# Routing to block 0: the last h2 ahead of the last logits, the list of rows in three pieces, an unread gather, block 0's rows in two halves

## The chip, the cores and the metric

One core of a Trainium2 chip runs the kernel. The metric is the device time of one execution in microseconds (us), lower is better.

## The reference

One encoder layer on 1024 tokens of width 1024, all in fp32: a modulation from a conditioning vector, a mixer with two convolution branches (most of the time up to 840 us, not touched here), and a mixture of experts with 32 experts. The part that matters is how tokens get to experts:

```python
lg = (xt @ w_rg) + b_rg                      # 4 groups, the best one is taken
g_idx = jnp.argmax(lg, axis=-1)
le = ((xt @ w_re) + b_re).reshape(n, N_GROUPS, EXPERTS_PER_GROUP)
le = jnp.take_along_axis(le, g_idx[:, None, None], axis=1)[:, 0]
top_l, top_i = lax.top_k(le, TOP_K)          # two experts of the group for each token
...
padded = ((counts + BLOCK_ROWS - 1) // BLOCK_ROWS) * BLOCK_ROWS
...
tok_buf = jnp.zeros((n_rows,), jnp.int32).at[dest].set(t_sorted)   # which token is in which row
xb = xt[tok_buf].reshape(n_blocks, BLOCK_ROWS, d)                  # blocks of 128 rows, one expert each
...
return (jax.nn.silu(xblk @ w_gate[e]) * (xblk @ w_up[e])) @ w_down[e]
```

The 2048 pairs of token and expert are sorted by expert into blocks of 128 rows. Each block goes through its expert's gate, up and down products, and the results are added to the residual. A last RMSNorm follows.

## The kernel before

The program is written by hand for five engines, with semaphores between them; what stands earlier in an engine's list is done earlier, and there is no scheduler. fp32 products are made of three passes over split operands (hi x hi, hi x lo, lo x hi): ACT rounds an operand to its `_hi` part, DVE subtracts to get `_lo`, TensorE (PE in the profile) does the passes.

**End of the mixer (up to about 945 us).** The output projection runs over 8 tiles of 128 tokens. For tile i, DVE makes the new residual (L1492, L1495), ACT its sum of squares (L960) and DVE `msq` (L1122); ACT takes the root (`take_root`), DVE makes `rstd` with a Newton step (L1127 to L1130, in `rms`) and h2, the normed rows (L1508, L1511). TensorE transposes the residual and multiplies it with the router's weights; DVE brings the result to `logits` (`logits_evac`, L1403). For the last two tiles this product is L1954, from transposed copies that ACT makes (`x1T_copy`, L942 and L944). POOL stores h2 in DRAM, as `d_h2`.

**Routing (945 to 971 us).** DVE picks groups and experts, TensorE counts and ranks the pairs; DVE then forms each pair's place, its block and its row (L1545 to L1554), and one-hot rows `oh_r` (L1558). The weights of the pairs, `w_tok`, are L1539 and L1540. The list of the tokens of blocks 0 and 1 comes early: TensorE multiplies one-hots (L2034, `tokens_of_first`), DVE makes `idx_0` from it (L1566, L1567), and POOL gathers the rows of h2 (L714). The whole list, for all blocks, needs 16 products (`rows_of_blocks`, L2042, each of which shows as two matmuls in the profile). 5 of them (`ROWS_FIRST`) stand ahead of the transposes of block 0's rows (L2062) and 11 behind. DVE turns them into `idx_all` (L1614, L1615), which POOL's later gathers read (`gather`, L704 and L706). `filler` (L1980) are matmuls whose results nobody reads. `tab` (L1573 to L1580) holds the blocks' experts and the loop's bounds.

**Expert blocks (from 971 us).** A weight operation, `gate_up(q, par, b)`, is a quarter of the gate and up products of block b: 12 matmuls with the weight chunk q and the rows' columns 2q and 2q + 1. `down` is the second product. The first blocks are laid out ahead of the loop. DVE's list there is `gu_split(0)`, `x_lo` (L1594, the low part of block 0's transposed rows), L1614, L1615, then `gu_split(1)` to `gu_split(3)`; SP loads the next expert's chunk q into the place of chunk q as soon as DVE has split it (`sp.wait_ge(gu_lo, q + 1)`). On TensorE the loop's turn for block 1 starts with the transposes of block 2's rows, which POOL has gathered through `idx_all`:

```python
pe.wait_ge(xg_full[1 - par], quad * 32 + (32 + s // 2 * 16))
pe.wait_ge(xTlo, b + 1)
rows_transpose(1 - par)
```

Of the kernel before, what the change touches and what calls it, by code (L numbers as in the profile page):

```python
# [26 lines left out]
F32 = mybir.dt.float32  # L27
# [45 lines left out]
def encoder_block(nc, x, c, w_ada, b_ada, g_norm1, w_in, conv_a, w_a_out, conv_b, b_conv_b, ln_g, ln_b,  # L73
# [15 lines left out]
    FILL_LIST, ROWS_FIRST = 5, 5  # L89
# [3 lines left out]
    with ExitStack() as ctx:  # L93
# [230 lines left out]
        s_nb, s_start, s_pend, s_cmp, s_tabp = sem("blocks_ready"), sem("starts_ps"), sem("ends_ps"), sem("ends_cmp"), sem("tab_ps")  # L324
# [280 lines left out]
        def _(pool):  # L605
# [80 lines left out]
            for i in range(NT):  # L686
# [3 lines left out]
                pool.dma_start(d_h2[i * P:(i + 1) * P, :], h2[:, i % 2, :]).then_inc(sp_h2, 16)  # L690
                pool.wait_ge(sp_x1, 16 * (i + 1))
# [83 lines left out]
        def _(act):  # L775
# [178 lines left out]
            for i in range(NT):  # L954
# [5 lines left out]
                a.activation(junk3[:], tile(M_XR + i), ACT.Square, accum_out=ss[:, i:i + 1]).then_inc(s_ss3, 1)  # L960
                if i == NT - 1:
                    x1T_copy(i)
                take_root(1, i)
                if i >= 1 and i < NT - 1:
# [43 lines left out]
            x_hi(0, 1)  # L1008
# [73 lines left out]
        def _(dve):  # L1082
# [35 lines left out]
            def rms(stage, i, logits_of=None):  # L1118
# [5 lines left out]
                if logits_of is not None:  # L1124
                    logits_evac(logits_of)
# [356 lines left out]
            for i in range(NT):  # L1482
# [20 lines left out]
                step(rms(1, i, NT - 2 if i == NT - 1 else None))  # L1503
# [11 lines left out]
                if i >= 1 and i <= N_LOW:  # L1515
                    x1T_lo(i - 1)
            logits_evac(NT - 1)
# [21 lines left out]
            step(v.tensor_tensor(w_tok[:, 0, :], row(6), row(1), ALU.mult))  # L1539
            step(v.tensor_tensor(w_tok[:, 1, :], w_tok[:, 0, :], row(5), ALU.mult))  # L1540

# [22 lines left out]
            dve.sem_inc(s_cmp, 1)  # L1564
# [7 lines left out]
            dve.wait_ge(s_tabp, 1)  # L1572
# [39 lines left out]
            x_lo(0, 1)  # L1612
# [3 lines left out]
            for q in range(1, 4):  # L1616
                gu_split(q, q + 1)
# [76 lines left out]
            dve.wait_ge(zx_full, 32)  # L1694
# [20 lines left out]
        def _(pe):  # L1715
# [337 lines left out]
            pe.wait_ge(s_cmp, 1)  # L2053
# [40 lines left out]
            rows_transpose(0)  # L2094
            rows_of_blocks(ROWS_FIRST, 2 * NT).then_inc(s_inv, 1)
            pe.wait_ge(xTlo, 1)
            for q in range(2):
                gate_up(q, 0, 0)
            pe.wait_ge(s_bcev, 4)
# [53 lines left out]
            pe.wait_ge(zx_full, 32)  # L2153
# [35 lines left out]
```

## Time and profile before

| | us |
|---|---|
| median of 3 runs (lowest, highest) | 1585.43 (1585.13, 1585.46) |
| the profiled execution's own time | 1586.02 |
| its span in the profile, first to last instruction | 1584.4 |
| PE busy / DVE busy / ACT busy / POOL busy | 1547.0 / 1306.1 / 679.4 / 305.7 |

The chain of waits is followed back from the last instruction to what released it at each step; here it is 90% PE, 4% DVE and 3% DMA. In the page's 40 slices of 39.6 us each, PE is busy for nine tenths or more in nearly all. A profile's rows give the start of an instruction or of a run of equal ones, its length, and in brackets how long the engine had stood before it and what released it.

### The profile page before, as it was taken

Reading aid. Unit: us, or ns where it says so; the run is one execution under the profiler, and the core shown is the slowest. Engines: PE = TensorE matmul, PEld = TensorE weight load, DVE = VectorE, ACT = ScalarE, POOL = GpSimd, SP = SyncE. Lnnn points to the kernel's source line nnn. Section 1 sums busy time; section 2 is a strip of 40 time slices with the busy share of each in tenths; the row PEclk is TensorE's granted clock in tenths of the full one; section 3 lists DMA queues with packets and bytes.
Section 4 is the critical chain, followed back from the end, with each engine's and each line's share of the span. In section 5 each row is a group of like instructions: output and inputs, shape, how many; then the busy total and the mean of one; then the engine's idle time right before and its main releaser. Section 6 shows DMA issues by size and latency. Waiting matters only on the chain.

```text
span 1584.4 us, 21209 instructions
## 1 busy us (share of the span) xinstructions
PE 1547.0 (98%) x7118; PEld 1267.0 (80%) x7118; DVE 1306.1 (82%) x1103; ACT 679.4 (43%) x580; POOL 305.7 (19%) x225
## 2 busy tenths in 40 slices
PE   8999999999999999999999999999999999999994
PEld 4788888888888888878888887888888888888882
DVE  5696969797978797798547578999999999999986
ACT  6501111111111011334213126777777777777764
POOL 2000000000000010000001003453344334433431
PEclk9999999999999999999999999999999999999997
DMA  9342323232323231744554337999999999999976
GB/s 359 97 120 69 117 91 108 93 114 72 119 66 119 66 120 54 239 130 132 178 175 157 125 141 285 408 389 398 389 372 376 389 382 394 383 392 394 381 274 239
DMA packets 167951, 352.61 MB, mean 223 GB/s; under 512 B 17479, under 2 KB 91239, under 8 KB 167907
## 3 DMA queue, kind: packets, MB, share of 16 engines
q1 hardware_dynamic: 150836, 309.57, 53.0%
q0 software_dynamic: 16992, 42.32, 8.8%
q8 instruction: 25, 0.41, 0.1%
q10 hardware_dynamic: 81, 0.17, 0.0%
q14 instruction: 17, 0.14, 0.0%
HBM read 324.90 MB, written 46.67 MB: 235 GB/s over the span
## 4 chain that ended last, share of the span: by engine, by line
PE 90%; DVE 4%; DMA 3%; issue 1%; ACT 1%; SPq 0%; DVEq 0%; POOLq 0%; POOL 0%; ACTq 0%
PE ps L1720 28%; PE ps L1722 28%; PE ps L1721 28%; PE ps L2062 2%; DMA xn<-in_x_dram 1%; PE ps L2067 1%; DMA w_raw<-in_w_in_dram 1%; DVE e_lo L1586 1%; DVE f_o L1684 0%; DVE s L1350 0%; PE ps L1926 0%; DMA e_raw<-in_w_up_dram 0%; PE ps L1849 0%; PE ps L1855 0%; PE ps L1980 0%
## 5 line engine op out<-in xcount | busy, mean ns | idle before, releaser
L1720 PE MATMUL ps<-A_hi,w_hi 128*128 128x512 f32 x1024 | 400.0, 391 | 2.0 <-DVE A_lo L1198 1.5
L1722 PE MATMUL ps<-A_hi,w_lo 128*128 128x512 f32 x1024 | 398.4, 389 | 0.0
L1721 PE MATMUL ps<-A_lo,w_hi 128*128 128x512 f32 x1024 | 398.4, 389 | 0.0
L1586 DVE TENSOR_TENSOR e_lo<-e_raw,e_hi 128x2048 fp32r<-128x2048 f32 x132 | 301.6, 2291 | 19.7 <-ACT e_hi L981 19.4
L1278 DVE SCALAR_TENSOR_TENSOR conv_acc_b<-glu,colc,conv_acc_b 128x1024 f32<-128x1024 f32 x232 | 298.0, 1285 | 10.2 <-DVE rows L1261 0.6
L981 ACT CAST e_hi<-e_raw 128x2048 fp32r<-128x2048 f32 x132 | 252.3, 1914 | 41.9 <-PE ps L1722 37.8
L1720 PEld LDWEIGHTS ps<-A_hi,w_hi 128*128 128x128 f32 x1024 | 192.2, 188 | 44.4 <-issue 3.6
L1721 PEld LDWEIGHTS ps<-A_lo,w_hi 128*128 128x128 f32 x1024 | 192.2, 188 | 40.4 <-issue 0.7
L1722 PEld LDWEIGHTS ps<-A_hi,w_lo 128*128 128x128 f32 x1024 | 192.2, 188 | 40.0
L1720 PE MATMUL ps<-e_hi,xT_hi 128*128 128x512 f32 x528 | 211.9, 401 | 0.0
L1722 PE MATMUL ps<-e_hi,xT_lo 128*128 128x512 f32 x528 | 206.2, 391 | 0.0
L1721 PE MATMUL ps<-e_lo,xT_hi 128*128 128x512 f32 x528 | 205.8, 390 | 0.0
L1590 DVE TENSOR_TENSOR e_lo<-e_raw,e_hi 128x2048 fp32r<-128x2048 f32 x64 | 146.1, 2285 | 0.0
L710 POOL DMA_INDIRECT d_x<-y_sb,s_idx x31 | 85.9, 2771 | 298.8 <-DVE y_sb L1609 268.8
L826 ACT CAST w_hi<-w_raw 128x1024 fp32r<-128x1024 f32 x72 | 73.7, 1047 | 156.7 <-PE ps L1722 153.8
L1115 DVE TENSOR_TENSOR w_lo<-w_raw,w_hi 128x1024 fp32r<-128x1024 f32 x72 | 88.1, 1223 | 60.7 <-ACT w_hi L826 57.5
L987 ACT CAST e_hi<-e_raw 128x2048 fp32r<-128x2048 f32 x64 | 122.4, 1914 | 35.0 <-PE ps L1722 34.2
L1722 PEld LDWEIGHTS ps<-e_hi,xT_lo 128*128 128x128 f32 x528 | 99.1, 188 | 21.7
L1720 PEld LDWEIGHTS ps<-e_hi,xT_hi 128*128 128x128 f32 x528 | 99.3, 188 | 19.0 <-DVE e_lo L1586 0.2
L1721 PEld LDWEIGHTS ps<-e_lo,xT_hi 128*128 128x128 f32 x528 | 99.3, 188 | 18.6
L1720 PE MATMUL ps<-e_hi,hT_hi 128*128 128x512 f32 x264 | 103.0, 390 | 2.8 <-DVE hT_lo L1603 2.8
L1722 PE MATMUL ps<-e_hi,hT_lo 128*128 128x512 f32 x264 | 102.8, 389 | 0.0
(341 smaller groups left out, 1964.2 us busy)
## 6 DMA issues: line engine op xcount, KB each, us to landing
e_raw<-in_w_gate_dram SPq DMA_DIRECT2D x132, 512.0 KB, 5.7
e_raw<-in_w_up_dram SPq DMA_DIRECT2D x132, 512.0 KB, 7.3
e_raw<-in_w_down_dram SPq DMA_DIRECT2D x66, 1024.0 KB, 7.9
w_raw<-in_w_in_dram SPq DMA_DIRECT2D x56, 512.0 KB, 4.3
stream<-in_w_ada_dram SPq DMA_DIRECT2D x36, 512.0 KB, 5.6
xn<-in_x_dram SPq DMA_DIRECT2D x8, 512.0 KB, 10.9
ada_a<-in_w_ada_dram SPq DMA_DIRECT2D x8, 512.0 KB, 10.0
d_short<-conv_acc_a POOLq DMA_DIRECT2D x8, 512.0 KB, 4.0
```

What stands on the lines that cost most here:

```text
L710: g.indirect_dma_start(d_x1, bass.IndirectOffsetOnAxis(ap=idx_ap, axis=0), rows_ap, None, bounds_check=S - 1, oob_is_err=False, compute_op ...
L826: a.copy(w_hi[:, slot, :], w_raw[:, slot, :]).then_inc(w_hi_done, 1)
L981: a.copy(e_hi[:, q, :], e_raw[:, q, :]).then_inc(gu_hi, 1)
L987: a.copy(e_hi[:, 4 + q, :], e_raw[:, 4 + q, :]).then_inc(d_hi, 1)
L1115: v.tensor_tensor(w_lo[:, slot, :], w_raw[:, slot, :], w_hi[:, slot, :].bitcast(F32), ALU.subtract).then_inc(w_lo_done, 1)
L1278: lstep(v.scalar_tensor_tensor(conv_acc_b[:], glu[:, t:t + S], w, conv_acc_b[:], ALU.mult, ALU.add))
L1586: v.tensor_tensor(e_lo[:, q, :], e_raw[:, q, :], e_hi[:, q, :].bitcast(F32), ALU.subtract).then_inc(gu_lo, 1)
L1590: v.tensor_tensor(e_lo[:, 4 + q, :], e_raw[:, 4 + q, :], e_hi[:, 4 + q, :].bitcast(F32), ALU.subtract).then_inc(d_lo, 1)
L1720: t.matmul(dst, st_hi, mv_hi, start=first, stop=False)
L1721: t.matmul(dst, st_hi, mv_lo, start=False, stop=False)
L1722: return t.matmul(dst, st_lo, mv_hi, start=False, stop=last)
L2062: last = t.transpose(ps[:, bank, k * P:(k + 1) * P], xg[:, slot, first:first + P], ident[:])
```

## The change

- ACT takes the root of the last tile ahead of the copy `x1T_last`, and DVE finishes the last tile's rstd and h2 before it brings the logits of tiles 6 and 7 in.
- The two operations of `w_tok` move behind the comparison that makes `cmp_b`, ahead of the wait for L2034's product.
- POOL gathers 128 rows of x, at indices 0, into the buffer of block 1's rows as soon as the last h2 has been sent to DRAM. Nothing reads them; the real gather of block 1 waits for it.
- Block 0's transposed rows are rounded (ACT) and subtracted (DVE) in two halves of 512 columns, with a semaphore of their own; the first two weight operations need only the first half.
- The whole list is made in three pieces: 5 products ahead of the transposes as before, 6 behind them, and 5 behind the first two weight operations. On DVE `no_row` and `idx_all` stand behind `gu_split(2)` instead of ahead of `gu_split(1)`.

```diff
@@ POOL, in the loop over tiles, i == 7
                 pool.dma_start(d_h2[i * P:(i + 1) * P, :], h2[:, i % 2, :]).then_inc(sp_h2, 16)
+                if i == NT - 1:
+                    step(g.memset(g_idx[:], 0))
+                    g.indirect_dma_start(xg[:, 1, :], None, x, bass.IndirectOffsetOnAxis(ap=g_idx[:, 1:2], axis=0),
+                                         bounds_check=S - 1, oob_is_err=False).then_inc(zx_full, 16)
@@ POOL, gathers of blocks 0 and 1
             for slot in range(2):
+                if slot == 1:
+                    pool.wait_ge(zx_full, 16)
@@ ACT
+                take_root(1, i)
                 if i == NT - 1:
                     x1T_copy(i)
-                take_root(1, i)
-                if i >= 1 and i < NT - 1:
+                elif i >= 1:
                     x1T_copy(i - 1)
...
-            x_hi(0, 1)
+            act.wait_ge(s_rows0, 1)
+            a.copy(xT_hi[:, 0, 0:H], ps[:, 2, 0:H]).then_inc(s_rows0, 1)
+            act.wait_ge(t_done, 1)
+            a.copy(xT_hi[:, 0, H:], ps[:, 2, H:]).then_inc(xThi, 1)
@@ DVE, rms and the loop over tiles
-                if logits_of is not None:
-                    logits_evac(logits_of)
...
-                step(rms(1, i, NT - 2 if i == NT - 1 else None))
+                step(rms(1, i))
...
+            logits_evac(NT - 2)
             logits_evac(NT - 1)
@@ DVE, routing
-            step(v.tensor_tensor(w_tok[:, 0, :], row(6), row(1), ALU.mult))
-            step(v.tensor_tensor(w_tok[:, 1, :], w_tok[:, 0, :], row(5), ALU.mult))
...
-            dve.sem_inc(s_cmp, 1)
+            dve.sem_inc(s_tabp, 1)
+            step(v.tensor_tensor(w_tok[:, 0, :], row(6), row(1), ALU.mult))
+            step(v.tensor_tensor(w_tok[:, 1, :], w_tok[:, 0, :], row(5), ALU.mult))
             dve.wait_ge(s_inv, 1)
@@ DVE, first blocks
             gu_split(0, 1)
-            x_lo(0, 1)
+            dve.wait_ge(s_rows0, 2)
+            v.tensor_tensor(xT_lo[:, 0, 0:H], ps[:, 2, 0:H], xT_hi[:, 0, 0:H].bitcast(F32), ALU.subtract).then_inc(s_rows0, 1)
+            gu_split(1, 2)
+            dve.wait_ge(xThi, 1)
+            v.tensor_tensor(xT_lo[:, 0, H:], ps[:, 2, H:], xT_hi[:, 0, H:].bitcast(F32), ALU.subtract).then_inc(xTlo, 1)
+            gu_split(2, 3)
             dve.wait_ge(s_inv, 2)
...
-            for q in range(1, 4):
-                gu_split(q, q + 1)
+            gu_split(3, 4)
@@ TensorE
-            rows_transpose(0)
-            rows_of_blocks(ROWS_FIRST, 2 * NT).then_inc(s_inv, 1)
-            pe.wait_ge(xTlo, 1)
+            for k in range(KT):
+                first = k % 2 * H + k // 2 * P
+                last = t.transpose(ps[:, 2, k * P:(k + 1) * P], xg[:, 0, first:first + P], ident[:])
+                if k == KT // 2 - 1:
+                    last.then_inc(s_rows0, 1)
+            last.then_inc(t_done, 1)
+            rows_of_blocks(ROWS_FIRST, ROWS_SECOND)
+            pe.wait_ge(s_rows0, 3)
             for q in range(2):
                 gate_up(q, 0, 0)
+            rows_of_blocks(ROWS_SECOND, 2 * NT).then_inc(s_inv, 1)
+            pe.wait_ge(xTlo, 1)
```

Two places of the engines' lists, written out. First TensorE, from the second part of the list's first piece to the first weight operation; `inv_b` and `oh_r` are the list's operands, `xg` the gathered rows. Before:

```order
L2042 MATMUL ps<-inv_b,oh_r 128x96 [waits one_hot_rows]
L2042 MATMUL ps<-inv_b,oh_r 128x96 x4
L2062 MATMUL ps<-ident,xg 128x128 [waits xg_full0,tab_ready]
L2062 MATMUL ps<-ident,xg 128x128 x7
L2042 MATMUL ps<-inv_b,oh_r 128x96 x11
L1720 MATMUL ps<-e_hi,xT_hi 128x512 [waits gu_lo,xT_lo_done]
L1721 MATMUL ps<-e_lo,xT_hi 128x512
```

With the change (its lines are some 11 to 45 further down in the file):

```order
L2053 MATMUL ps<-inv_b,oh_r 128x96 [waits one_hot_rows]
L2053 MATMUL ps<-inv_b,oh_r 128x96 x4
L2107 MATMUL ps<-ident,xg 128x128 [waits xg_full0,tab_ready]
L2107 MATMUL ps<-ident,xg 128x128 x7
L2053 MATMUL ps<-inv_b,oh_r 128x96 x6
L1731 MATMUL ps<-e_hi,xT_hi 128x512 [waits gu_lo,first_rows_half]
```

and behind the 24 matmuls of the first two weight operations:

```order
L1733 MATMUL ps<-e_hi,xT_lo 128x512
L1731 MATMUL ps<-e_hi,xT_hi 128x512
L1732 MATMUL ps<-e_lo,xT_hi 128x512
L1733 MATMUL ps<-e_hi,xT_lo 128x512
L2053 MATMUL ps<-inv_b,oh_r 128x96 x5
L2119 TENSOR_LOAD tab [waits tab_ready,rows_act,xT_lo_done]
```

11 products stood between the transposes and the first weight operation, and now 6; the other 5 have moved behind two weight operations, and the first of those waits for half of block 0's rows only.

Second DVE, from the last step of `tab` through the first weight splits (`e_lo`); `xT_lo` is the low part of block 0's rows, `no_row` and `idx_all` are made from the list. Before:

```order
L1580 TENSOR_SCALAR tab<-par_f 1x1 [waits dve_step]
L1586 TENSOR_TENSOR e_lo<-e_raw,e_hi 128x2048 [waits gu_hi]
L1594 TENSOR_TENSOR xT_lo<-ps,xT_hi 128x1024 [waits xT_hi_done]
L1614 TENSOR_SCALAR no_row<-ps 128x48 [waits inverse_ps]
L1615 SCALAR_TENSOR_TENSOR idx_all<-ps,no_row 128x48 [waits dve_step]
L1586 TENSOR_TENSOR e_lo<-e_raw,e_hi 128x2048 [waits gu_hi] x3
```

With the change:

```order
L1587 TENSOR_SCALAR tab<-par_f 1x1 [waits dve_step]
L1593 TENSOR_TENSOR e_lo<-e_raw,e_hi 128x2048 [waits gu_hi]
L1620 TENSOR_TENSOR xT_lo<-ps,xT_hi 128x512 [waits first_rows_half]
L1593 TENSOR_TENSOR e_lo<-e_raw,e_hi 128x2048 [waits gu_hi]
L1623 TENSOR_TENSOR xT_lo<-ps,xT_hi 128x512 [waits xT_hi_done]
L1593 TENSOR_TENSOR e_lo<-e_raw,e_hi 128x2048 [waits gu_hi]
L1626 TENSOR_SCALAR no_row<-ps 128x48 [waits inverse_ps]
L1627 SCALAR_TENSOR_TENSOR idx_all<-ps,no_row 128x48 [waits dve_step]
L1593 TENSOR_TENSOR e_lo<-e_raw,e_hi 128x2048 [waits gu_hi]
```

`xT_lo` has become two rows of 512 columns, and two more weight splits now stand ahead of `no_row`, the row that waits for the list (`inverse_ps`).

## Rows read from the trace of the kernel before

**Rows 1.** timeline of PE; columns: start, length (us), engine, line, operation, [idle before <- releaser]

```profile
983.84 1.09 PE L2062 MATMUL ps<-ident,xg 128*128 128x128 f32 x8 [1.01 <-DVE xT_lo L1594]
...
997.38 0.49 PE L1720 MATMUL ps<-e_hi,hT_hi 128*128 128x512 f32 x1 [1.02 <-DVE hT_lo L1603]
```

**Rows 2.** timeline of DVE, 965 to 998 us, same columns

```profile
965.71 2.29 DVE L1586 TENSOR_TENSOR e_lo<-e_raw,e_hi 128x2048 fp32r<-128x2048 f32 x1 [0.17 <-issue]
969.38 1.23 DVE L1594 TENSOR_TENSOR xT_lo<-ps,xT_hi 128x1024 fp32r<-128x1024 f32 x1 [1.39 <-ACT xT_hi L991]
970.77 0.21 DVE L1614 TENSOR_SCALAR no_row<-ps 128x48 f32<-128x48 f32 x1 [0.16 <-PE ps L2042]
...
971.14 11.27 DVE L1586 TENSOR_TENSOR e_lo<-e_raw,e_hi 128x2048 fp32r<-128x2048 f32 x5
...
996.57 0.68 DVE L1603 TENSOR_TENSOR hT_lo<-ps,hT_hi 128x512 fp32r<-128x512 f32 x1
```

**Rows 3.** timeline of DVE, 929 to 947 us

```profile
929.79 0.16 DVE L1127 RECIPROCAL rstd<-root 128x1 f32<-128x1 f32 x1 [0.34 <-ACT root L779]
...
942.59 0.15 DVE L1122 TENSOR_SCALAR msq<-ss 128x1 f32<-128x1 f32 x1 [1.26 <-ACT junk L960]
944.15 0.26 DVE L1403 SCALAR_TENSOR_TENSOR logits<-ps,rstd,cst 128x36 f32<-128x36 f32 x1 [1.40 <-PE ps L1954]
944.32 0.15 DVE L1127 RECIPROCAL rstd<-root 128x1 f32<-128x1 f32 x1
...
945.15 1.28 DVE L1508 SCALAR_TENSOR_TENSOR h<-stream,rstd,rows 128x1024 f32<-128x1024 f32 x1
946.35 0.25 DVE L1403 SCALAR_TENSOR_TENSOR logits<-ps,rstd,cst 128x36 f32<-128x36 f32 x1
```

**Rows 4.** timeline of ACT, the copy of the last tile

```profile
942.46 1.00 ACT L942 COPY x1T_last<-ps 128x1024 f32<-128x1024 f32 x1
```

**Rows 5.** timeline of PE, the last router product

```profile
943.86 1.95 PE L1954 MATMUL ps<-w_r,x1T_last 128*128 128x36 f32 x16
```

**Rows 6.** timeline of DVE, 954 to 961 us

```profile
954.45 0.17 DVE L1539 TENSOR_TENSOR w_tok<-gsm 128x8 f32<-128x8 f32 x1
...
960.93 0.16 DVE L1566 TENSOR_SCALAR no_row<-ps 128x2 f32<-128x2 f32 x1 [0.66 <-PE ps L2034]
```

**Rows 7.** timeline of PE, 958 to 977 us

```profile
958.62 2.27 PE L2034 MATMUL ps<-inv,oh_r 128*128 128x2 f32 x16 [1.82 <-DVE oh_r L1558]
...
961.07 4.64 PE L1980 MATMUL ps<-rows,ones 128*128 128x256 f32 x10
...
967.26 1.04 PE L2062 MATMUL ps<-ident,xg 128*128 128x128 f32 x8
968.14 2.59 PE L2042 MATMUL ps<-inv_b,oh_r 128*128 128x96 f32 x22
970.66 0.50 PE L1720 MATMUL ps<-e_hi,xT_hi 128*128 128x512 f32 x1
...
976.33 1.03 PE L2062 MATMUL ps<-ident,xg 128*128 128x128 f32 x8
```

**Rows 8.** busy time by stretch (PE, PEld, DVE, ACT, POOL), granted clock, DMA share, GB/s

```profile
961.00:965.00 4.00, 4.00 (x11) 3.20 (x10) 3.65 (x9) 1.14 (x2) 2.45 (x2) 0.50 0.06 13
```

**Rows 9.** timeline of POOL, 962 to 975 us

```profile
962.25 1.86 POOL L714 DMA_INDIRECT xg<-d_h,idx  x1 [2.29 <-DVE idx L1567]
964.41 1.02 POOL L714 DMA_INDIRECT xg<-d_h,idx  x1 [0.30 <-issue]
971.28 2.18 POOL L704 COPY g_idx<-idx_all 128x1 int32<-128x1 int32 x1 [5.85 <-DVE idx_all L1615]
974.32 2.20 POOL L706 DMA_INDIRECT xg<-d_h,g_idx  x1 [0.85 <-POOL g_idx L704]
```

**Rows 10.** source line L706, all gathers through g_idx in the expert loop

```profile
DMA to landing us min/median/max: 4.3/6.9/10.8
```

**Rows 11.** DMA issues of 970 to 975 us: count, us to landing

```profile
xg<-d_h,g_idx POOLq DMA_INDIRECT x1, 7.0
```

More of the change, by code:

```diff
@@ L88, in encoder_block @@
     N_FIRST = 2
-    FILL_LIST, ROWS_FIRST = 5, 5
+    FILL_LIST, ROWS_FIRST, ROWS_SECOND = 5, 5, 11
     NR = NG + NE
@@ L323, in encoder_block @@
         s_e = sem("exp_in")
-        s_nb, s_start, s_pend, s_cmp, s_tabp = sem("blocks_ready"), sem("starts_ps"), sem("ends_ps"), sem("ends_cmp"), sem("tab_ps")
+        s_nb, s_start, s_pend, s_tabp, s_rows0 = sem("blocks_ready"), sem("starts_ps"), sem("ends_ps"), sem("ends_cmp_then_tab_ps"), sem("first_rows_half")
         s_ohr, s_inv = sem("one_hot_rows"), sem("inverse_ps")
@@ L1115, in split, with rms @@
                 v.tensor_tensor(w_lo[:, slot, :], w_raw[:, slot, :], w_hi[:, slot, :].bitcast(F32), ALU.subtract).then_inc(w_lo_done, 1)
-            def rms(stage, i, logits_of=None):
+            def rms(stage, i):
                 n = stage * NT + i + 1
@@ L1571, in _ @@
             dve.sem_inc(s_ohr, 1)
-            dve.wait_ge(s_tabp, 1)
+            dve.wait_ge(s_tabp, 2)
             step(v.tensor_scalar(tab[:, 0:NBLK], ps[0:1, 2, 0:NBLK], float(NE - 1), None, ALU.min))
@@ L1693, in _ @@
                 tile_out(i, 0)
-            dve.wait_ge(zx_full, 32)
+            dve.wait_ge(zx_full, 48)
             dve.wait_ge(y_ev, n_before + CREDIT_Y)
@@ L2052, in _ @@
             last.then_inc(s_inv, 1)
-            pe.wait_ge(s_cmp, 1)
+            pe.wait_ge(s_tabp, 1)
             t.matmul(ps[0:1, 2, 0:NBLK + 1], ones[0:NE, 0:1], cmp_b[:], start=True, stop=True).then_inc(s_tabp, 1)
@@ L2152, in _ @@
                 down(q, n_before * 2 + (q + 1), 1, 0)
-            pe.wait_ge(zx_full, 32)
+            pe.wait_ge(zx_full, 48)
             for h in range(2):
```

## The prediction

> **What bounds the kernel now.** I read the page's chain of waits first: nine tenths of the span is TensorE, so the question is only where TensorE waits. In the page's slices PE is busy for nine tenths or more all through the expert blocks, which cost the same however early they begin. So I looked for the last two waits of TensorE ahead of that stretch, in the timeline of PE [rows 1]. At 983.84 it had stood 1.01 us for DVE's xT_lo, at 997.38 it had stood 1.02 us for DVE's hT_lo. After 997.38 there is no other: **what moves the start at 997.38 moves the end, one for one, and nothing else in this stretch does.**
>
> Next I followed DVE back from hT_lo [rows 2]. From no_row at 970.77 the rows join without a hole: idx_all, five weight splits in 11.27 us (2.25 us each, from one start to the next), and on to hT_lo at 996.57. The last holes lie ahead of it: 1.39 us for ACT's xT_hi and 0.16 us for the matmuls of L2042, the list of all blocks' rows. So the fill of the expert loop is bound by DVE from 970.77 on, and it began when TensorE had finished the list. TensorE itself had 1.0 us to spare.
>
> **The change part by part.** *Last h2 first.* Before, DVE took msq of tile 7 at 942.59, then waited for the logits of tile 6 until 944.15, and only then rstd (944.32), h2 (945.15) and the logits of tile 7 (946.35) [rows 3]. In tile 6, where nothing stood between, the reciprocal (929.79) started 0.34 us after the end of msq, which takes 0.15: 0.49 us from start to start [rows 3]. The same here gives 943.08, h2 at 943.08 + 0.83 = 943.91, and DVE free at 945.11. The price: ACT's copy of x1T_last, which started at 942.46 [rows 4], now stands behind the root, about 0.4 us later, so it ends near 943.9, and the last router matmuls begin at about 943.95 instead of 943.86 [rows 5]. For tile 6 the same 16 matmuls gave DVE its data 2.0 us after their start (my estimate from their 1.95 us and the hand-over), so the logits of tile 7 come at 945.95 instead of 946.35: **0.40 us gained**; the matmuls, not h2, are then last.
>
> *w_tok later.* Two operations of 0.17 us [rows 6], with their hand-overs 0.4 us, leave the chain ahead of the places and go into the hole of 0.66 us in which DVE waits for the matmuls of L2034 [rows 6]. They are hidden as long as that hole is over 0.4 us; nothing in the change shortens it. **0.40 us gained**, 0.80 in all.
>
> *TensorE up to the gather.* The matmuls of L2034 start 0.8 us earlier (957.82 for 958.62), and so do the fillers (961.07) and the transposes of block 0's rows (967.26, now 966.46) [rows 7]. These were behind the fillers, not behind the gather: TensorE had no wait there. Of 961 to 965 the granted clock was 0.50, the lower level of 1.2 GHz [rows 8]; it had fallen after 1.82 us of standing and 2.27 us of two-column matmuls. I take it that it falls again; the other case is a rival.
>
> *The unread gather.* The gather of block 0 took 1.86 us on POOL, that of block 1 behind it 1.02 [rows 9]. At most 0.84 us of that is first use, and since TensorE was late rather than the rows, it is worth nothing here. Its own transfer of 512 KB lies behind the h2 store in the same queue, while POOL only waits for that store. I cost it at nothing; without this cover the real gather would come 1 to 2 us later and eat the 0.8 us.
>
> *Rows in halves, list in three pieces.* After the eight transposes (0.88 us) only 6 of the 11 pairs of list matmuls stand ahead of the first weight operation: 2.52 us x 6/11 = 1.37 [rows 7]. It starts at 966.46 + 0.88 + 1.37 = 968.71 instead of 970.66, **1.95 us earlier**. The first half of the rows is ready by then: four transposes to 966.9, ACT's half copy to about 967.7 (half of the whole one and a start), DVE's half subtract of 0.7 us (as hT_lo, the same size, 0.68 [rows 2]) to 968.5. DVE's first weight split, now 964.91 to 967.16 (965.71 less 0.8, plus 2.25), is in time too.
>
> But the list is finished later. Two weight operations took 970.66 to 976.33, 5.67 us [rows 7]: 968.71 + 5.67 = 974.38, plus the other 5 pairs, 1.15, gives 975.53, and DVE's no_row at 975.64, against 970.77: **4.87 us later**. On DVE, no_row now stands behind three weight splits instead of one. They and the two halves are done at 968.5 + 2.25 + 0.65 + 2.25 = 973.6. DVE then stands for 2.0 us, and behind that wait are idx_all, the fourth weight split and the whole fill. The pair of no_row and idx_all takes 0.37 (970.77 to 971.14), the split 2.25: 975.64 + 0.37 + 2.25 = 978.26. Before it was 971.14 + 3 x 2.25 = 977.89. **So 0.37 us are lost on DVE**, in spite of the 1.95 us on TensorE; with no hole behind, hT_lo and TensorE's start at 997.38 move by +0.37.
>
> *Who else waits for the list.* POOL's copy for the third gather (block 2's rows) waits for idx_all: 971.28, the gather at 974.32 [rows 9]. With 4.87 us added, it is issued at 979.19. From issue to landing this line takes 4.3 us at least, and this gather took 7.0 [rows 10, 11]: 983.5 to 986.2. TensorE asks for the rows where it took them at 983.84 (now 984.21, behind xT_lo). With the 1.02 us to spare behind it, the end moves by arrival - 983.84 - 1.02: nothing more than the 0.37 at 4.3 us, +1.33 at 7.0. The loads of the weights that share the engines are as dense as before; I take 6.2 us, near the upper end: 985.39, so +0.53.
>
> The profiled run took 1586.02 us (span 1584.4, 1.6 around it), 0.6 above the median of 1585.43; I apply the difference to the median: 1585.43 + 0.53 = **1586.0 us**, with +0.37 to +1.33 for this case alone.
>
> **The rivals.** *The clock doesn't fall.* TensorE now stands 0.7 to 0.8 us less ahead of L2034. If the level stays at 2.4 GHz, the fillers take 2.3 us instead of 4.64 [rows 7]. Then DVE's first split (967.16) and the half subtract behind it decide: weight operation at 967.9, no_row at 974.83, 0.81 us earlier than above. That is -0.44 to +0.5, or 1585.0 to 1585.9. For it: the stretch is shorter; against it: its largest part, the two-column matmuls, is unchanged.
>
> *The early start on TensorE reaches the end.* If DVE were not the bound, -1.95 us would come out: 1583.5. It needs the wait for the list on DVE to vanish, that is, the list to be done by 973.6, 1.9 us sooner than I work out. Against it: the rows of DVE without a hole.
>
> *A second fall of the clock (slower).* TensorE ends block 0's gate_up at about 982.1 (975.53 + 0.88 + 5.67) and then stands until 984.2, or until the gather lands, up to 986.2: 2.1 to 4.1 us, where it stood 1.01. It decides from a landing of about 985.5 on. Before, the lower level held through the whole of 961 to 965 [rows 8], and half the work is done in such a stretch: 2 us lost in those 4, and something at either side of them. With +2 to +3.5 on top of the forecast the time is 1588.0 to 1589.5. The Trainium skill, "TensorE: Matmul & The Clock Gate", Part 1, says that the throttled state is the default and that only activity releases it; by this rule the longer gap is a danger. The trace agrees at one place, ahead of the stretch of [rows 8]; the gaps of [rows 1] show nothing of it.
>
> *The unread gather delays the real one* (queue or POOL), 1 to 2 us behind 966.5: then the 0.8 us and part of the 1.95 are gone, +1 to +2.5, about 1587.2.
>
> **How the numbers follow.** The forecast 45%, clock stays 28%, early start reaches the end 10%, second fall 9%, delayed gather 8%. The forecast is 1586.0. For 8 in 10 I leave out the second fall and half of the early start: 1584.2 to 1588.0. A measurement of this kernel tells 0.2% from no change, 3.2 us: below 1582.3 lies next to nothing of these cases (3%), above 1588.6 most of the second fall and a tail of the late gather (8%), between them 89%.
>
> **What would show it.** In the changed profile: h2 of tile 7 near 943.9; transposes of block 0 near 966.5; the first weight operation near 968.7; a hole of about 2 us on DVE ahead of no_row, which comes near 975.6; the fourth split ending near 978.3; block 2's gather issued near 979 and the transposes that wait for it at 984 to 985.5; the first down product near 998. It is wrong if DVE has no hole there, if the granted clock is at its upper level through the fillers, or if the first down product starts before 996.

## The result, and the profile after

| us | before | changed |
|---|---|---|
| median of the executions (lowest, highest) | 1585.47 (1584.62, 1588.58), 22 runs | 1588.07 (1586.65, 1592.67), 22 runs |
| profiled execution's own time / its span | 1586.02 / 1584.4 | 1587.28 / 1585.6 |
| first product of `down` on TensorE | 997.38 | 999.29 |

The ratio is 1.0014, 95% interval [1.0008, 1.0019]: slower, by less than the 0.2% named as what can be told from no change. The median is 0.07 above the upper end of the range and 2.1 above the forecast. Taken as a ratio it is 2.2 us on the 1585.43 that the forecast started from, 1587.65; that and the profiled execution lie inside. (Of an experiment below, e_front_only, one execution in 12 took 2248.03 us at a mean granted clock of 0.651; it stands in that run's median and in no ratio.)

Times of the two traces are compared after a shift. The last tile's second residual operation on DVE starts at 940.59 and not, as before, at 939.94: the changed execution was 0.65 late before it reached any edit. I take 0.65 off each time of after when I set it beside one of before. All experiments' traces are treated in the same way, from that same operation.

First the timeline of DVE in the changed kernel (start, length, line, operation, wait and releaser), which answers to [rows 2, 3, 6]; `...` stands for rows left out, here and in all fences:

```profile
940.59 1.23 DVE L1502 TENSOR_TENSOR stream<-s,stream 128x1024 f32<-128x1024 f32 x1
...
944.57 1.28 DVE L1515 SCALAR_TENSOR_TENSOR h<-stream,rstd,rows 128x1024 f32<-128x1024 f32 x1
945.77 0.25 DVE L1410 SCALAR_TENSOR_TENSOR logits<-ps,rstd,cst 128x36 f32<-128x36 f32 x1
946.60 0.26 DVE L1410 SCALAR_TENSOR_TENSOR logits<-ps,rstd,cst 128x36 f32<-128x36 f32 x1 [0.57 <-PE ps L1965]
...
960.48 0.17 DVE L1571 TENSOR_TENSOR w_tok<-w_tok,gsm 128x8 f32<-128x8 f32 x1
960.68 0.16 DVE L1573 TENSOR_SCALAR no_row<-ps 128x2 f32<-128x2 f32 x1
...
965.46 2.29 DVE L1593 TENSOR_TENSOR e_lo<-e_raw,e_hi 128x2048 fp32r<-128x2048 f32 x1 [0.17 <-issue]
967.67 0.68 DVE L1620 TENSOR_TENSOR xT_lo<-ps,xT_hi 128x512 fp32r<-128x512 f32 x1
...
975.27 0.21 DVE L1626 TENSOR_SCALAR no_row<-ps 128x48 f32<-128x48 f32 x1 [1.92 <-PE ps L2053]
975.51 0.21 DVE L1627 SCALAR_TENSOR_TENSOR idx_all<-ps,no_row 128x48 int32<-128x48 f32 x1
975.64 6.69 DVE L1593 TENSOR_TENSOR e_lo<-e_raw,e_hi 128x2048 fp32r<-128x2048 f32 x3
...
996.36 0.68 DVE L1610 TENSOR_TENSOR hT_lo<-ps,hT_hi 128x512 fp32r<-128x512 f32 x1
```

The front edits are there: the last logits stand at 946.60 with a wait for the matmuls, and `w_tok` fills the hole ahead of `no_row`. The 1.39 us in which DVE stood for xT_hi are gone, and 1.92 us ahead of `no_row` have come instead. TensorE in the changed kernel, for [rows 1, 7]:

```profile
958.48 1.95 PE L2045 MATMUL ps<-inv,oh_r 128*128 128x2 f32 x16 [1.42 <-DVE oh_r L1563]
960.36 0.24 PE L2065 MATMUL ps<-cmp_b,ones 32*1 32x49 f32 x2
960.53 2.43 PE L1991 MATMUL ps<-rows,ones 128*128 128x256 f32 x10
964.00 1.35 PE L2053 MATMUL ps<-inv_b,oh_r 128*128 128x96 f32 x10 [1.05 <-DVEq L1578]
965.77 1.07 PE L2107 MATMUL ps<-ident,xg 128*128 128x128 f32 x8 [0.42 <-DMA xg<-d_h,idx]
...
968.41 0.50 PE L1731 MATMUL ps<-e_hi,xT_hi 128*128 128x512 f32 x1 [0.26 <-DVE xT_lo L1620]
...
973.98 1.25 PE L2053 MATMUL ps<-inv_b,oh_r 128*128 128x96 f32 x10
...
985.36 1.49 PE L2073 MATMUL ps<-ident,xg 128*128 128x128 f32 x8 [3.76 <-DMA xg<-d_h,g_idx]
...
999.29 0.39 PE L1731 MATMUL ps<-e_hi,hT_hi 128*128 128x512 f32 x1
```

At 985.36 TensorE had stood 3.76 us, where it stood 1.01, and the releaser is now block 2's gather and not DVE. At 999.29 it waits for nobody: it is late itself. POOL in the changed kernel, for [rows 9]:

```profile
962.06 1.74 POOL L720 DMA_INDIRECT xg<-d_h,idx  x1 [0.79 <-POOL idx_all L703]
...
975.78 2.18 POOL L708 COPY g_idx<-idx_all 128x1 int32<-128x1 int32 x1 [10.68 <-DVE idx_all L1627]
978.82 2.19 POOL L710 DMA_INDIRECT xg<-d_h,g_idx  x1 [0.85 <-POOL g_idx L708]
```

And busy time by stretch (PE, PEld, DVE, ACT, POOL), granted clock, DMA share, GB/s, for [rows 8]:

```profile
961.00:965.00 4.00, 2.95 (x19) 2.37 (x18) 3.61 (x10) 1.40 (x2) 2.74 (x3) 1.00 0.32 119
...
982.00:986.00 4.00, 0.65 (x6) 0.65 (x7) 3.96 (x5) 3.49 (x3) 1.40 (x2) 0.99 1.02 387
986.00:990.00 4.00, 4.00 (x15) 3.29 (x14) 4.00 (x3) 3.15 (x3) 2.24 (x2) 0.59 1.00 393
990.00:994.00 4.00, 4.00 (x21) 3.35 (x20) 4.00 (x3) 1.92 (x1) 3.14 (x2) 1.00 1.02 406
```

The clock stayed at 2.4 GHz through the fillers, where it had been at 1.2 in the trace of before, and it fell behind the new stand: 0.59 between 986 and 990, with 15 matmuls counted where the next four us have 21. TensorE needs 13.93 us from the transposes at 985.36 to 999.29. Before, the same work took 13.54, of which 1.02 was a wait.

Last, TensorE's wait for the last expert's `down` and its last products, first before and then in the changed kernel:

```profile
1553.65 0.49 PE L1720 MATMUL ps<-e_hi,hT_hi 128*128 128x512 f32 x1 [1.77 <-DVE hT_lo L1603]
1560.94 1.88 PE L2159 MATMUL ps<-y_prev,same_token 128*128 128x512 f32 x4
```

```profile
1555.44 0.49 PE L1731 MATMUL ps<-e_hi,hT_hi 128*128 128x512 f32 x1 [1.74 <-DVE hT_lo L1610]
1562.72 1.88 PE L2177 MATMUL ps<-y_prev,same_token 128*128 128x512 f32 x4
```

### The profile page after: what moved, and what is told of

It is laid out like the page before. It is cut to its first block, busy times and chain, and to the rows that moved or that the text cites. A ratio compares the mean times of both kernels' runs of the same rounds, so it can differ in the third digit from the quotient of the medians.

```text
span 1585.6 us, 21215 instructions
## 1 busy us (share of the span) xinstructions
PE 1544.8 (97%) x7118; PEld 1265.8 (80%) x7118; DVE 1306.5 (82%) x1104; ACT 680.0 (43%) x581; POOL 302.1 (19%) x227
## 4 chain that ended last, share of the span: by engine, by line
PE 90%; DVE 4%; DMA 3%; issue 1%; ACT 1%; POOL 0%; SPq 0%; DVEq 0%; POOLq 0%; ACTq 0%
PE ps L1731 29%; PE ps L1733 29%; PE ps L1732 29%; PE ps L2073 2%; DMA xn<-in_x_dram 1%; PE ps L2078 1%; DMA w_raw<-in_w_in_dram 1%; DVE f_o L1695 0%; DVE s L1357 0%; PE ps L1937 0%; DMA xg<-d_h,g_idx 0%; PE ps L1860 0%; PE ps L1866 0%; ACT B_hi L902 0%; DVE B_lo L1323 0%
```

## The experiments

Three theories stood at the start. **Theory 1**: block 2's rows are late, since the list is; TensorE stands for them and its clock falls. **Theory 2**: DVE's hole ahead of `no_row` is what costs. **Theory 3**: the unread gather delays something. All runs in one table; "before" is the kernel before on the same chip. Each interval reaches 0.0009 either way, which is 1.4 us, so a difference of two medians of less than that is weak. The fourth column is the time from the start of `stream` on DVE to the first product of `down` on TensorE, the difference of two starts in the trace (57.44 before, 58.70 in the changed kernel).

| run | median (before) | ratio [95%] | to `down` | stand ahead of block 2's transposes, releaser | clock right behind it |
|---|---|---|---|---|---|
| a_list_ahead | 1585.87 (1586.17) | 1.0000 [0.9991, 1.0009] | 59.97 | 2.72, gather | full |
| b_third_gather_direct | 1586.46 (1586.17) | 1.0004 [0.9995, 1.0013] | 56.57 | 2.22, xT_lo | full |
| c_gap_filled (5) | 1587.60 (1586.17) | 1.0008 [0.9999, 1.0017] | 59.37 | 2.23, gather | half |
| d_no_unread | 1589.14 (1586.17) | 1.0018 [1.0009, 1.0027] | 58.26 | 3.26, gather | half |
| e_front_only | 1585.14 (1585.96) | 0.9994 [0.9985, 1.0003] | 55.74 | 1.10, xT_lo | full |
| f_pieces_only | 1589.54 (1585.96) | 1.0020 [1.0011, 1.0029] | 60.26 | 3.83, gather | half |
| c2_gap_filled_8 | 1587.12 (1585.96) | 1.0011 [1.0003, 1.0020] | 58.47 | 1.66, gather | full |
| g_list_ahead_idx_early | 1583.69 (1585.96) | 0.9986 [0.9978, 0.9995] | 54.56 | 0.62, xT_lo | full |
| after_again | 1588.29 (1586.00) | 1.0018 [1.0009, 1.0028] | 58.16 | 3.27, gather | half |
| c3_gap_filled_8_again | 1588.29 (1586.00) | 1.0018 [1.0009, 1.0027] | 58.61 | 1.79, gather | full |
| h_all_direct | 1583.67 (1586.00) | 0.9989 [0.9980, 0.9998] | 54.56 | 1.04, xT_lo | full |
| j_list_ahead_no_unread | 1584.04 (1586.00) | 0.9986 [0.9977, 0.9996] | 54.67 | 0.45, xT_lo | full |

**The third gather without its copy (b_third_gather_direct).** POOL alone is changed, and only for block 2's gather: its offsets are read from `idx_all` itself.

```diff
+            def gather_known(slot, blk):
+                pool.sem_inc(p_copy, 1)
+                g.indirect_dma_start(xg[:, slot, :], None, d_h2, bass.IndirectOffsetOnAxis(ap=idx_all[:, blk:blk + 1], axis=0),
+                                     bounds_check=S - 1, oob_is_err=False).then_inc(xg_full[slot], 16)
...
-            gather(0, 2, 3)
+            gather_known(0, 2)
```

> The only edit is on POOL: the gather of block 2's rows reads its index column from idx_all itself, without the copy of 2.2 us and the hand-over of 0.85 us. Late rows: it is issued near 975.8 instead of 978.8 and lands near 982.4, ahead of xT_lo at 983.7; TensorE's stand falls from 3.8 to about 2.1 us, the clock stays up, the down product starts near 997.2 behind hT_lo: 2 to 3 us under the changed kernel, 1585 to 1586. DVE's hole: nothing on DVE or TensorE's lists has changed, so 1588 as before. Unread gather: 1588.

DVE keeps its hole of 1.92 us. POOL issues the gather 2.2 us sooner (I had expected 3.0; the time from idx_all to the gather fell by the copy alone), and TensorE's two waits are those of the kernel before again, 2.22 and 0.83 us where they were 1.01 and 1.02 (timelines of POOL and PE, and one stretch, in three fences):

```profile
976.62 2.20 POOL L709 DMA_INDIRECT xg<-d_h,idx_all  x1 [11.50 <-PE ps L2079]
```

```profile
983.84 1.09 PE L2079 MATMUL ps<-ident,xg 128*128 128x128 f32 x8 [2.22 <-DVE xT_lo L1607]
997.19 0.49 PE L1737 MATMUL ps<-e_hi,hT_hi 128*128 128x512 f32 x1 [0.83 <-DVE hT_lo L1616]
```

```profile
986.00:990.00 4.00, 4.00 (x19) 3.31 (x18) 4.00 (x3) 4.00 (x3) 3.18 (x2) 1.00 1.02 407
```

The time is 0.3 over before, where the changed kernel is 2.6 and 2.3 over it (first result, after_again). So by the medians the late rows, with what follows from them, are 2.0 to 2.3 us of the result (resampling the listed times of both kernels puts this between 0.7 and 3.6); theory 2 can't explain those, since its hole is untouched here.

**The list ahead again (a_list_ahead).**

```diff
-            rows_of_blocks(ROWS_FIRST, ROWS_SECOND)
+            rows_of_blocks(ROWS_FIRST, 2 * NT).then_inc(s_inv, 1)
             pe.wait_ge(s_rows0, 3)
             for q in range(2):
                 gate_up(q, 0, 0)
-            rows_of_blocks(ROWS_SECOND, 2 * NT).then_inc(s_inv, 1)
```

> Late rows (theory 1: the end is set by block 2's rows, gathered through idx_all, which waits for the list's last piece behind two weight operations; TensorE's long stand then lowers its clock on top): with the whole list ahead of the weight operations idx_all comes at about 973.7 instead of 975.5 on the changed kernel's scale, the gather lands about 1.8 us sooner, the stand of 3.8 us shrinks to about 1 us, no fall of the clock: 2 to 3 us under the changed kernel, 1585 or somewhat less. DVE's hole (theory 2: the 1.92 us in which DVE waits for the list make hT_lo late, and that alone sets the start of the down product): the hole goes, 1.9 us under the changed kernel, the wait ahead of the down product is for hT_lo. Unread gather (theory 3: its transfer holds up the stores and gathers behind it): no change, 1588.

DVE's hole is gone, but `no_row` still stands behind the third weight split, and in the profiled execution the rows were late again (timelines of DVE and PE):

```profile
968.93 2.29 DVE L1593 TENSOR_TENSOR e_lo<-e_raw,e_hi 128x2048 fp32r<-128x2048 f32 x1 [0.17 <-issue]
...
977.13 0.20 DVE L1626 TENSOR_SCALAR no_row<-ps 128x48 f32<-128x48 f32 x1
977.36 0.21 DVE L1627 SCALAR_TENSOR_TENSOR idx_all<-ps,no_row 128x48 int32<-128x48 f32 x1
```

```profile
988.28 1.09 PE L2073 MATMUL ps<-ident,xg 128*128 128x128 f32 x8 [2.72 <-DMA xg<-d_h,g_idx]
```

That execution, the slowest of the 11, had lost time further up: its clock was at half in 946 to 950 and in 964 to 968. The 11 times reach from 1583.42 to 1588.87, with a median that equals before's. Both theories had expected some 2 us of gain here, so this time doesn't tell them apart. What it shows is where the list is late. From the start of DVE's first weight split to the start of idx_all it is 10.05 us in the changed kernel (975.51 - 965.46), 8.43 here (977.36 - 968.93), 5.25 in g below (971.18 - 965.93) and 5.30 before. So of the 4.8 us, the list's place on TensorE is 1.6 and its place on DVE 3.2.

**Without the unread gather (d_no_unread).** The edit takes out the gather at indices 0 and its waits:

```diff
-                if i == NT - 1:
-                    step(g.memset(g_idx[:], 0))
-                    g.indirect_dma_start(xg[:, 1, :], None, x, bass.IndirectOffsetOnAxis(ap=g_idx[:, 1:2], axis=0),
-                                         bounds_check=S - 1, oob_is_err=False).then_inc(zx_full, 16)
...
-                if slot == 1:
-                    pool.wait_ge(zx_full, 16)
...
```

> The changed kernel without the unread gather. Late rows and DVE's hole: block 0's transposes start at most 0.4 us sooner (they waited 0.42 us for the gather) and the first real gather is at most 0.1 to 0.8 us longer on POOL; neither reaches the end: 1588 within 0.5. Unread gather: the h2 store lands 0.6 us sooner and the gathers behind it too: about 0.5 to 2 us under the changed kernel.

Timeline of PE:

```profile
984.83 1.76 PE L2067 MATMUL ps<-ident,xg 128*128 128x128 f32 x8 [3.26 <-DMA xg<-d_h,g_idx]
```

Block 0's gather took 1.85 us on POOL and block 1's 1.02. Behind the unread one block 0's took 1.74 in the first profile of the changed kernel and 1.03 in the second (after_again), and block 1's 1.00. The stand and the fall of the clock are there without it, and the time is 3.0 over before, not less than the changed kernel's. Theory 3 is gone, and the unread gather is worth 0.1 to 0.8 us on an engine that was not the last.

**Fillers in the gap (c_gap_filled with 5, c2_gap_filled_8, c3_gap_filled_8_again).** Ahead of TensorE's wait for block 2's rows stand 5 or 8 unread matmuls:

```diff
+            for _ in range(8):
+                t.matmul(ps[:, 3, 0:2 * P], ones[:], rows[:, GT1, 0:2 * P], start=True, stop=True)
```

> Five filler products of 256 columns (about 2.5 us) stand on TensorE between block 0's last weight operation and the wait for block 2's rows. Late rows with the clock: the rows still land near 985.3, but the clock doesn't fall behind the stand, which cost 1.8 us in the profiled execution (3.65 us at the lower level): 1 to 2 us under the changed kernel, about 1586.5, and a narrower spread. If the clock matters nothing: 1588, or later by what the fillers stick out. DVE's hole and unread gather: 1588.

> The changed kernel with eight unread matmuls of 256 columns on TensorE behind the second pair of weight operations, ahead of its wait for the third gather's rows. Left as it is: the rows' lateness. They run from about 981.6 to 985.3 (0.45 us each at the full clock, by the 0.49 us that the fillers in front of the list take), so that TensorE does no long standing ahead of the rows of block 2. Theory 1a (of what the changed kernel loses at this place, about half is the clock, which falls to 1.2 GHz in the stand of 3.8 us and gives 3.65 us at half speed): the clock stays at 1.00 behind 985.4, and the time is 1 to 1.8 us under the changed kernel's, near before's plus 0.5. Theory 1b (it is the lateness alone): no difference to the changed kernel, or up to 0.4 slower by the last filler's overhang.

> The changed kernel with eight unread matmuls ahead of TensorE's wait for the third gather's rows, once more, beside the changed kernel itself. By the profiles, from the transposes of block 2's rows to the first down product it is 12.35 us at the full clock and 13.93 where the clock fell. Theory 1a (the clock is 1.6 us of the loss): the clock stays at full behind the transposes again, and the time is 0.8 to 1.6 us under the changed kernel's. Theory 1b (lateness alone): the same as the changed kernel, or up to 0.4 over it.

With 5 a stand of 2.23 us was left, and the clock fell again; in b it had held behind one of 2.22, so the length of the stand does not decide alone. The median with 5 is 1.4 over before, where the changed kernel's is 2.3 and 2.6 over it, although in the profile the clock fell. With 8 it held, in both profiles. This is c2_gap_filled_8, its timeline of PE and one stretch:

```profile
986.80 1.09 PE L2073 MATMUL ps<-ident,xg 128*128 128x128 f32 x8 [1.66 <-DMA xg<-d_h,g_idx]
...
999.15 0.39 PE L1731 MATMUL ps<-e_hi,hT_hi 128*128 128x512 f32 x1
```

```profile
986.00:990.00 4.00, 3.20 (x18) 2.81 (x19) 4.00 (x3) 4.00 (x4) 1.20 (x2) 1.00 1.01 410
```

From the transposes to the first `down` it is 12.35 us here, and 12.36 in c3; where the clock fell it is 13.93 (changed kernel), 13.98 (d) and 13.94 (c): **the fall costs 1.6 us**. The times do not settle what it is worth in the end. c2 lies 1.2 over before, where the changed kernel lies 2.3 and 2.6 over it, as theory 1a had it; c3, the same kernel, is at 1588.29 beside 1588.29 of the changed kernel on the same chip, as theory 1b had it. In the two profiles TensorE had the rows 7.9 and 8.0 us after the start of the gather (978.90 and 978.94), against 6.5 and 6.05 in the two of the changed kernel, which eats what the clock gave back. Why they landed later, and whether they do so in all executions, these runs don't tell. The price of the fall is read from the traces, and no timed run shows it by itself.

**The front edits alone (e_front_only).** The kernel before with the hunks of the change for h2 and `w_tok`, and nothing else:

```diff
...
-                step(rms(1, i, NT - 2 if i == NT - 1 else None))
+                step(rms(1, i))
...
+            logits_evac(NT - 2)
             logits_evac(NT - 1)
...
             dve.sem_inc(s_cmp, 1)
+            step(v.tensor_tensor(w_tok[:, 0, :], row(6), row(1), ALU.mult))
+            step(v.tensor_tensor(w_tok[:, 1, :], w_tok[:, 0, :], row(5), ALU.mult))
             dve.wait_ge(s_inv, 1)
```

> The kernel before with two of the changes alone: the last h2 ahead of the last logits, and w_tok behind the comparison. No halves, no list in three pieces, no unread gather. Theory 1 (what costs time in the changed kernel is the late list, by which the third gather's rows land after TensorE asks for them): nothing of that is here, so the 0.8 us of these two edits should come through: TensorE at the list's end, DVE's no_row, xT_lo and hT_lo all about 0.8 us sooner than in the kernel before (seen from the start of the last tile's residual), the third gather landing at about 977 to 979, ahead of xT_lo; about 0.8 us less than before, 0.3 to 1.2. A rival, that the two edits themselves bring nothing (TensorE's fillers and the clock eat it): same as before within 0.2. Theory 3, that these edits bring a stand of TensorE of their own (matmuls of the first blocks' tokens earlier, the clock falling at another place): 0.5 to 1.5 us over before.

Timeline of DVE:

```profile
965.79 2.29 DVE L1584 TENSOR_TENSOR e_lo<-e_raw,e_hi 128x2048 fp32r<-128x2048 f32 x1 [0.17 <-issue]
968.43 1.22 DVE L1592 TENSOR_TENSOR xT_lo<-ps,xT_hi 128x1024 fp32r<-128x1024 f32 x1 [0.35 <-ACT xT_hi L991]
```

0.82 less in the medians; the interval just includes no change. In the trace hT_lo starts 54.92 after `stream` (995.83 - 940.91), before 56.63 (996.57 - 939.94): 1.71 sooner. 0.89 of them are there at the first weight split (24.88 for 25.77), which is what the front edits bring; the other 0.82 come behind it, where the clock did not fall at the fillers and DVE stood 0.35 for xT_hi and not 1.39.

**The halves and pieces alone (f_pieces_only).** The kernel before with the hunks for the halves, the list in three pieces and DVE's new order; no h2 first, no `w_tok`, no unread gather. Against the changed kernel, its DVE and POOL read:

```diff
-                step(rms(1, i))
+                step(rms(1, i, NT - 2 if i == NT - 1 else None))
...
-            logits_evac(NT - 2)
...
-                if slot == 1:
-                    pool.wait_ge(zx_full, 16)
...
```

> The kernel before with the halves of block 0's rows, the list in three pieces and DVE's new order alone; not the last h2 first, not w_tok later, no unread gather. Theory 1 (late rows of block 2 and a fall of TensorE's clock in the stand for them): the list, the third gather and its landing are as late against DVE's first weight split as in the changed kernel, TensorE stands 3 to 4 us for the gather and its clock falls to half behind that; the 0.8 us of the other edits are missing, so 2.5 to 3.5 us over before, and as much or up to 0.8 over the changed kernel. Theory 2 (DVE's hole of 1.9 us ahead of no_row costs): hT_lo is late by 0.4 and TensorE waits for it: 0.3 to 0.6 us over before.

Timeline of PE and one stretch:

```profile
986.81 1.40 PE L2068 MATMUL ps<-ident,xg 128*128 128x128 f32 x8 [3.83 <-DMA xg<-d_h,g_idx]
```

```profile
986.00:990.00 4.00, 3.19 (x13) 2.81 (x14) 4.00 (x3) 4.00 (x4) 1.72 (x1) 0.68 1.02 416
```

3.6 over before: the whole loss lies in this part, and the front edits had taken some of it back.

**List and idx_all early (g_list_ahead_idx_early).** a_list_ahead, with `no_row` and `idx_all` on DVE ahead of the second half of the rows:

```diff
             gu_split(1, 2)
-            dve.wait_ge(xThi, 1)
-            v.tensor_tensor(xT_lo[:, 0, H:], ps[:, 2, H:], xT_hi[:, 0, H:].bitcast(F32), ALU.subtract).then_inc(xTlo, 1)
-            gu_split(2, 3)
             dve.wait_ge(s_inv, 2)
...
+            dve.wait_ge(xThi, 1)
+            v.tensor_tensor(xT_lo[:, 0, H:], ps[:, 2, H:], xT_hi[:, 0, H:].bitcast(F32), ALU.subtract).then_inc(xTlo, 1)
+            gu_split(2, 3)
             gu_split(3, 4)
```

> The changed kernel with the whole list of all blocks' rows ahead of the first two weight operations again (as before), and on DVE no_row and idx_all behind the first half of the rows and the second weight split, ahead of the second half. The halves, the front edits and the unread gather stay. Theory 1: idx_all is done at about 971 to 972, the third gather lands at about 980 to 981, ahead of the second half's needs and of the end of the second pair of weight operations; TensorE doesn't stand for the gather; the last weight split of block 0 ends with no hole in DVE ahead of it, so the gain of the two front edits comes through: 0.8 to 1.5 us under before, 2 to 3.5 under the changed kernel. Theory 2 (the halves themselves cost, by their second start on ACT and DVE and by TensorE's waits at two places): same as before or 0.5 over it.

Timelines of DVE, POOL and PE:

```profile
968.74 2.28 DVE L1593 TENSOR_TENSOR e_lo<-e_raw,e_hi 128x2048 fp32r<-128x2048 f32 x1
970.94 0.20 DVE L1623 TENSOR_SCALAR no_row<-ps 128x48 f32<-128x48 f32 x1
971.18 0.21 DVE L1624 SCALAR_TENSOR_TENSOR idx_all<-ps,no_row 128x48 int32<-128x48 f32 x1
971.30 0.68 DVE L1626 TENSOR_TENSOR xT_lo<-ps,xT_hi 128x512 fp32r<-128x512 f32 x1
971.90 8.89 DVE L1593 TENSOR_TENSOR e_lo<-e_raw,e_hi 128x2048 fp32r<-128x2048 f32 x4
```

```profile
971.45 0.19 POOL L708 COPY g_idx<-idx_all 128x1 int32<-128x1 int32 x1 [5.77 <-DVE idx_all L1624]
972.49 2.58 POOL L710 DMA_INDIRECT xg<-d_h,g_idx  x1 [0.85 <-POOL g_idx L708]
```

```profile
982.22 1.09 PE L2073 MATMUL ps<-ident,xg 128*128 128x128 f32 x8 [0.62 <-DVE xT_lo L1601]
995.63 0.49 PE L1731 MATMUL ps<-e_hi,hT_hi 128*128 128x512 f32 x1 [0.92 <-DVE hT_lo L1610]
```

DVE has neither the old hole nor the new one. From the start of its first weight split to hT_lo it takes 28.89 us (965.93 to 994.82), against 30.86 before, 30.90 in the changed kernel and 30.04 in e_front_only. The time is 2.3 under before, and more than I had expected (1.5 at most), since I had not counted what the halves give on DVE, 1.15 of the 30.04: this version beats both kernels.

**All gathers direct (h_all_direct), and the same without the unread gather (j_list_ahead_no_unread).** On top of g, the third and fourth gathers read `idx_all` itself (h), or the unread gather goes (j, with the edit of d_no_unread). `gather_known` is that of b.

```diff
-            gather(0, 2, 3)
+            gather_known(0, 2)
...
-            gather(1, 3, 4)
+            gather_known(1, 3)
```

> The changed kernel with the whole list ahead of the first two weight operations, idx_all behind the second weight split, and the third and fourth gathers reading idx_all directly, without POOL's copies into g_idx. Since in the version without the last step DVE's rows are without a hole and TensorE waits for DVE's xT_lo (0.62) and hT_lo (0.92) and not for rows, theory 1 expects nothing from it: the same as that version, 1583.7 within 0.8, the gather about 1 us sooner. A rival (rows still late in some executions, so that the copies cost there): 0.5 to 1.5 us under it, with less spread.

> The changed kernel with the whole list ahead of the first two weight operations and idx_all behind the second weight split, without the unread gather. If the unread gather is worth nothing (the gather of block 0 took 1.85 us without it and 1.74 with it): the same as with it, 1583.7 within 0.8. If its first use matters once nothing else is late: up to 0.8 us over that.

Both the same as g: with the rows early, neither the copy nor the unread gather is on the path. The gather of h came 0.2 us sooner than g's and not 1 (31.19 us behind `stream` for 31.42): the copy takes 0.19 in g, and the 0.85 between it and the gather stays without it, as in b. The changed kernel itself once more:

> The changed kernel once more, beside the kernel with eight fillers on the same chip. Theory 1 expects 2 to 3 us over before, TensorE 3.3 to 3.9 us without work ahead of block 2's rows, and the granted clock at half for 3 to 4 us behind that.

## Why the prediction was right or wrong

**What bounds the kernel** held for TensorE. From the first `down` to the last expert's it takes 556.27 us before and 556.15 in the changed kernel (1553.65 - 997.38, 1555.44 - 999.29). There is another wait behind 997.38, against what I had written, but it is the same in both (1.77 and 1.74). The first `down` starts 1.91 us later and TensorE's last products 1.78 later; 0.65 of that had been lost ahead of the edits, which leaves 1.26 (999.29 - 0.65 - 997.38). The spans are only 1.2 apart, since behind the start of those last products it took 22.9 us for 23.5 before. That end takes 22.8 to 24.0 in the 14 profiles, so two spans can differ by 1 us that no edit made, and that 1.2 is near 1.26 is chance.

**h2 first and `w_tok`** were sized right. The last logits came 0.40 sooner (946.60 - 0.65 against 946.35), and the operation behind them in the routing that I can compare, L1550 (L1545 before), 0.79 sooner. The median of e_front_only agrees with 0.8, though its interval includes no change.

**The unread gather** was rightly costed at nothing (d, j). TensorE did wait 0.42 us for block 0's rows in the changed kernel, but stood once more behind that, 0.26 us for DVE's xT_lo, so the rows were not last.

**TensorE to the first weight operation**: I had said 968.71 with the clock at half. It stayed at full, which I had named as a sign of being wrong, and 968.41 - 0.65 = 967.76 is the figure of the rival (967.9). Which of the two an execution takes is not settled by the change: the clock held there in both profiles of the changed kernel and in those of b, c, e, f, h and j, and was at 0.57 to 0.67 in 961 to 965 in d, c2, c3 and g, of which c2 and c3 are the changed kernel up to there. Neither shows in the first `down` of g against h, both 54.56, because DVE decides.

**DVE's hole** was right: 1.92 for 2.0. Its end was not: with the faster list hT_lo came 0.86 sooner than before and not 0.37 later; 0.81 of the 1.23 between them are the clock, by the figures of the rival in which it doesn't fall. The step left a bound on DVE that was not there, and TensorE took its place.

**The third gather's landing** was near: issued at 978.17 after the shift (979.19 forecast, with the clock at half), there 6.5 us later for 6.2, so 984.71 for 985.39. **The step that failed is its price.** I had taken arrival minus 983.84, less TensorE's 1.02 us to spare, and nothing else; with the measured arrival that is 0.87 - 1.02, less than nothing. The sum of the step lacked a term, the clock behind the stand. By the traces the 1.26 are 0.87 (rows later) - 1.19 (from the transposes to `down` 12.35 without the wait, where it was 13.54 with it) + 1.58 (half the clock from 985.9 to 989.3, not shifted; 13.93 less 12.35). My own numbers had the stand: from 982.1 to 985.39 is 3.3 us, longer than the 1.82 ahead of the fall that [rows 7, 8] show. I had the fall as a rival, at 1588.0 to 1589.5, which is where the median came out, and "from a landing of about 985.5 on". The rows landed 0.8 sooner than that; the stand was still 3.76 us, since TensorE had ended block 0 sooner too (981.60 - 0.65 = 980.95 for 982.1). 9% for it was too little. The range had been drawn without this fall, so that the outcome lies at its upper edge, and not clear of it, is luck and no merit of the sum. The Trainium skill, "TensorE: Matmul & The Clock Gate", Part 1, which I had weighed there, says that the throttled state is the default; the trace agrees at 986 to 990 (0.59).

The medians lie 2.3 to 2.6 apart, the two profiles 1.26. The terms by the medians of the timed runs, each no surer than the 1.4 us of its run's interval: front edits -0.8 (e); halves and list in pieces, with the rows not late, +1.1 (b at +0.3 against e at -0.8), of which the traces show 0.86 on DVE, 30.90 for 30.04 from the first weight split to hT_lo; late rows +2.0 to +2.3 (changed kernel against b). That they make 2.3 to 2.6 together is no check, since each is taken from the one before. Only the late rows, and g against the changed kernel, stand clear of the scatter. Theory 2 was not wrong as a part: by the traces the halves give 1.15 on DVE (g against e) and the hole takes 2.01 (30.90 against 28.89). What the late rows cost, 0.87 in place and 1.58 of clock less the slack, is seen in profiles; how it divides over the timed executions stays open, since with the gap filled the rows landed later in both profiles, and its two timed runs disagree.

The **early start that reaches the end** was a rival at 10%. It didn't happen, because the list that let TensorE start early was also what DVE and POOL needed; g, which leaves the list where it was and keeps the halves, gives 2.3 us.

## What to carry to other kernels

Work taken off an engine's path to start it earlier must be followed to everyone who reads its result: here the list of rows was worth more to POOL's gather, 10 us later, than to the engine that made it. Where a forecast has TensorE standing longer than it stood in the trace, add the clock behind the stand as a term of the sum, and not as a rival. Here the clock fell behind all four stands of 3.3 to 3.8 us (both profiles of the changed kernel, d, f), behind one of three of 2.2 to 2.7 (c; not a and b) and behind neither of 1.7 and 1.8 (c2, c3). And splitting an operand is a gain where it closes a hole on the engine that bounds; put the small operations that start a transfer into the place that it frees.

## What the runs showed that I had not expected

A copy of one column on POOL lasts until the DVE split that runs beside it ends. In the changed kernel it started 0.14 after the split's start and took 2.18, ending with it (977.96, the split 975.64 + 2.28 = 977.92), and the trace of before has the same 2.18 [rows 9]; in g, beside the subtract of 512 columns that reads PSUM, the same copy took 0.19. With 0.85 to the next instruction it is 3.0 us from the copy's start to the gather's, or 1.0. The Trainium skill, "SBUF — State Buffer", section "SBUF: two separate sides", says that VectorE and GpSimd share a pair of ports, and that an operation of VectorE with two inputs in SBUF holds it for its whole length against one of GpSimd that reads SBUF. The trace agrees, with these two lengths.

The executions of the changed kernel spread by 6.5 us, and their time follows the mean clock granted: in its 33 timed executions it rises by 0.77 us per 0.001 of clock lost (correlation -0.88), in 101 of the kernel before by 0.39 (-0.43). The profiles show falls of 3 to 7 us at varying places (946 to 950 in f, to 953 in a, 961 to 965 in d, c2, c3 and g, 960 to 967 before). I had read it so: where TensorE is the last everywhere, each fall reaches the end, and where it has 1 us to spare ahead of DVE, part of it is covered. The runs do not bear that out. In g and h TensorE stands 0.6 to 1.0 us for DVE, near the 1.0 of before, and their times rise by 0.77 and 0.86 us per 0.001 (11 executions each, -0.81 and -0.89). Why the kernel before rises by less stays open.
